# Layer 1's FFN: the sums of h move from GpSimd to VectorE, and the waits at the seams of the down projection move

**Profile.** The page is one execution under the profiler, slowest core; times in us unless marked ns, Lnnn a source line. Parts: engine busy times, 40 slices in busy tenths (PEclk is TensorE's granted clock), DMA queues, the critical chain, the costliest instruction groups (busy, mean ns, idle before and its releaser), DMA issues.

```text
span 2004.4 us, 31689 instructions
## 1 busy us (share of the span) xinstructions
PE 1904.9 (95%) x12738; PEld 1785.5 (89%) x12738; DVE 1313.2 (66%) x2088; ACT 628.3 (31%) x888; POOL 75.8 (4%) x100
## 2 busy tenths in 40 slices
PE   5999978999999999998999999999999899999998
PEld 4998757889999999997899899899898899899997
DVE  5977657687747765775655655655658746565666
ACT  1326733232212211214323323323323424243343
POOL 0001020000000000001010010010005100000000
PEclk8999988999999999999999999999999999999999
DMA  8521044324434443422221122121121232232222
GB/s 276 176 67 43 1 148 129 88 64 142 152 106 126 128 132 99 143 86 95 74 84 65 65 92 64 64 93 64 67 60 43 58 90 63 75 100 59 85 65 74
DMA packets 209453, 185.46 MB, mean 93 GB/s; under 512 B 10865, under 2 KB 190513, under 8 KB 209329
## 3 DMA queue, kind: packets, MB, share of 16 engines
q1 hardware_dynamic: 205408, 172.27, 27.9%
q0 software_dynamic: 3616, 11.29, 1.6%
q10 hardware_dynamic: 305, 0.10, 0.0%
HBM read 176.42 MB, written 7.21 MB: 92 GB/s over the span
## 4 chain that ended last, share of the span: by engine, by line
PE 80%; DVE 13%; ACT 3%; issue 2%; SPq 1%; DMA 1%; DVEq 0%; ACTq 0%
PE acc L660 48%; PE mix L1142 8%; PE acc L1236 4%; PE acc L1142 3%; PE acc L1267 2%; PE acc L1283 2%; DVE tbuf L2041 2%; DVE h_lo L1991 1%; DVE xT L2015 1%; PE mix L1256 1%; PE mix L751 1%; PE mix L1236 1%; DVE w_lo L1903 1%; PE mix L887 1%; SPq L457 1%
## 5 line engine op out<-in xcount | busy, mean ns | idle before, releaser
L660 PE MATMUL acc<-h_hi,w_hi 128*128 128x320 f32 x1504 | 349.7, 314 | 9.7 <-issue 3.5
L660 PE MATMUL acc<-h_lo,w_hi 128*128 128x320 f32 x1504 | 346.2, 312 | 5.5 <-DVE h_lo L1991 4.4
L660 PE MATMUL acc<-h_hi,w_lo 128*128 128x320 f32 x1504 | 345.3, 311 | 0.0
L1346 ACT ACTIVATE w_hi<-raw 128x2048 fp32r<-128x2048 f32 x80 | 153.0, 1914 | 408.1 <-PE acc L660 395.6
L1903 DVE TENSOR_TENSOR w_lo<-raw,w_hi 128x2048 fp32r<-128x2048 f32 x80 | 183.3, 2291 | 132.2 <-ACT w_hi L1346 129.2
L660 PEld LDWEIGHTS acc<-h_hi,w_hi 128*128 128x128 f32 x1504 | 252.5, 190 | 14.8 <-issue 11.4
L660 PEld LDWEIGHTS acc<-h_lo,w_hi 128*128 128x128 f32 x1504 | 253.2, 189 | 8.4 <-DVE h_lo L1991 6.6
L660 PEld LDWEIGHTS acc<-h_hi,w_lo 128*128 128x128 f32 x1504 | 254.1, 190 | 0.0
L2015 DVE SCALAR_TENSOR_TENSOR xT<-acc,mod,xT 128x128 f32<-128x128 f32 x336 | 127.0, 434 | 140.9 <-PE acc L660 136.5
L2041 DVE SCALAR_TENSOR_TENSOR tbuf<-ada_raw,scond,tbuf 128x256 f32<-128x256 f32 x392 | 172.7, 482 | 7.0
L660 PE MATMUL acc<-gq,w_hi 128*128 128x320 f32 x704 | 135.8, 310 | 9.8 <-DVE w_lo L2524 4.7
(11 more groups left out here) (434 smaller groups left out, 3741.0 us busy)
## 6 DMA issues: line engine op xcount, KB each, us to landing
ada_raw<-in_l_w_ada_dram SPq DMA_DIRECT2D x68, 512.0 KB, 4.7
raw<-in_l_w_in_dram SPq DMA_DIRECT2D x64, 512.0 KB, 4.5
raw<-in_l_w_gate_dram SPq DMA_DIRECT2D x44, 512.0 KB, 5.2
raw<-in_l_w_up_dram SPq DMA_DIRECT2D x44, 512.0 KB, 5.0
raw<-in_l_w_down_dram SPq DMA_DIRECT2D x32, 512.0 KB, 4.7
raw<-in_l_w_out_dram SPq DMA_DIRECT2D x24, 512.0 KB, 4.5
raw<-in_l_w_ada_dram SPq DMA_DIRECT2D x18, 512.0 KB, 4.6
raw<-in_l_w_down_dram SPq DMA_DIRECT2D x16, 384.0 KB, 3.7
```

The costliest lines, as they stand in the source:

```text
L660: last = mm(acc[:, 2 * r + b, 0:HALF], w[:, k * cols + col:k * cols + col + P], x[:, k, b * HALF:(b + 1) * HALF], start=(k == 0 and n == 0 ...
L1346: act(w_hi[s][:, :], raw[s][:, :], ACT.Copy).then_inc(S[f"w_hi{s}"], ac.up(f"w_hi{s}"))
```

**Starting point.**

- median of 3 runs: 2006.12 us (2004.9 to 2007.03)
- profiled execution: time, span: 2005.98 us, 2004.4 us
- granted TensorE clock, mean: 0.981
- busy: TensorE: 1904.9 us, 95%
- busy: VectorE: 1313.2 us, 66%
- busy: ScalarE: 628.3 us, 31%
- busy: GpSimd: 75.8 us, 4%
- share of the chain that ended last: TensorE, VectorE: 80%, 13%
- GpSimd's four sums of h: from, to: 1544.91, 1558.5 us

**Task.**

```python
def swiglu(h, w_gate, w_up, w_down):          # w_gate, w_up: 1024 x 2816; w_down: 2816 x 1024
    return (jax.nn.silu(h @ w_gate) * (h @ w_up)) @ w_down

h = rmsnorm(x, p["norm_ffn"]) * (1.0 + sc2) + sh2
x = x + g2 * swiglu(h, p["w_gate"], p["w_up"], p["w_down"])
return rmsnorm(x, final_norm)
```

**Change tried.** VectorE makes T1 to T4 (`t_sum`) in the order T3, T1, T2, T4 among its own work of the two plain tiles, and GpSimd's sums are gone. The parts of T3 and T2 are made before T1's, and T4's last. The first pair waits for two low parts before P6, for the third before P5. The wait for the acc banks moves from before a pair to before P7, each pair for its own bank. The first two tiles of each down projection are interleaved (`down_two`): all but the last FFN tile for both, then the last for both. VectorE's sums of weights for the next chunk's first pair are made in parts between the down projection's last tiles, and ScalarE's copy of P1 (`seed`) no longer waits for these tiles.

```diff
-        T_PLACES = [(HIGH_K, LAST_T), (LOW_K, LAST_T), (LOW_K, FIRST_T), (HIGH_K, FIRST_T)]
-        T_OF = dict(zip(("T3", "T1", "T2", "T4"), T_PLACES))
+        T_PLACES = [(HIGH_K, LAST_T), (LOW_K, FIRST_T), (LOW_K, LAST_T), (HIGH_K, FIRST_T)]
+        T_OF = dict(zip(("T3", "T2", "T1", "T4"), T_PLACES))
 # TensorE
+                def down_two(s, nf, cols, last_pair):
+                    r = [next_tile() for _ in range(2)]
+                    for ks in (range(nf - 1), range(nf - 1, nf)):
+                        for d in range(2):
+                            if d and ks[0] == 0:
+                                eng.wait_ge(S["bank_by_dve"], dve_at[last_pair, "C21"])
+                            for k in ks:
+                                if d == 0:
+                                    eng.wait_ge(S["gu_ready"], pe.next("gu_ready"))
+                                for n, (w, x) in enumerate(((w_hi[s], 0), (w_lo[s], 0), (w_hi[s], 1))):
+                                    for b in range(2):
+                                        last = mm(acc[:, 2 * r[d] + b, 0:HALF], w[:, k * cols + d * P:k * cols + (d + 1) * P],
+                                                  gq[:, k, x, b * HALF:(b + 1) * HALF],
+                                                  start=k == n == 0, stop=k == nf - 1 and n == 2)
+                            if k == nf - 1:
+                                last.then_inc(S[f"acc_ready{r[d]}"], pe.up(f"acc_ready{r[d]}"))
...
-                        eng.wait_ge(S["h_ready"], pe.next("h_ready", 3))
+                        eng.wait_ge(S["h_ready"], pe.next("h_ready", 2))
                     eng.wait_ge(S["bank_by_act"], act_at[i, "seed"])
                     product(Y_, "S2", "T2", False)
                     if i >= 2:
                         eng.wait_ge(S["bank_by_dve"], dve_at[i - 2, "C21"])
+                    if n < 2:
+                        eng.wait_ge(S[f"acc_free{r0 ^ i % 2}"], pe.now(f"acc_free{r0 ^ i % 2}"))
                     product(W_, "S3", "T3", True)
                     eng.wait_ge(S["bank_by_act"], act_at[i, "U2"])
+                    if i == 0:
+                        eng.wait_ge(S["h_ready"], pe.next("h_ready"))
                     product(Y_, "S1", "T1", False)
...
-                        for r in range(2):
-                            eng.wait_ge(S[f"acc_free{r}"], pe.now(f"acc_free{r}"))
...
-                        if n == 0 and f0:
-                            for r in range(2):
-                                eng.wait_ge(S[f"acc_free{r}"], pe.now(f"acc_free{r}"))
...
-                            if d == 1:
-                                eng.wait_ge(S["bank_by_dve"], dve_at[i - 1, "C21"])
+                            if d == 0:
+                                down_two(s, nf, cols, i - 1)
+                            if d < 2:
+                                continue
 # ScalarE
                         if f == 1:
+                            t_high(1)
                             t_high(2)
+                            seed(0)
                             t_high(3)
...
                             three_sums(0)
                             t_high(0)
-                            t_high(1)
-                            seed(0)
                     if f0:
                         seed(i)
+                        tile_of()
...
                                 three_sums(i)
-                            pass_tiles(cols // P)
+                                for _ in range(cols // P - 1):
+                                    ac.skip(f"acc_ready{tile[0] % 2}")
+                                    tile[0] += 1
+                            else:
+                                pass_tiles(cols // P)
 # VectorE (add_blocks is now the first sum alone, add_on the second, add_last the third; add_all all three)
+                def t_sum(n, a, b, op):
+                    ks, cols = T_PLACES[n]
+                    tt(h_full[:, ks, cols], h_full[:, a[0], a[1]], h_full[:, b[0], b[1]], op).then_inc(S["normed"], v.up("normed"))
...
                         if f == 1:
+                            t_low(0)
+                            t_low(1)
+                            add_last(0)
+                            t_sum(3, T_PLACES[1], T_PLACES[3], ALU.add)
                             t_low(2)
-                            t_low(3)
...
                             a11(0)
                             add_blocks(0)
+                            add_on(0)
                         gu_low(f)
                         if f == 0:
+                            t_sum(0, T_PLACES[2], T_PLACES[0], ALU.subtract)
+                            t_sum(2, T_PLACES[1], T_PLACES[2], ALU.subtract)
+                            eng.wait_ge(S[v.last], v.ended())
+                            t_sum(1, T_PLACES[0], T_PLACES[1], ALU.subtract)
+                            eng.wait_ge(S[v.last], v.ended())
                             three_low(0)
-                            t_low(0)
-                            t_low(1)
+                        else:
+                            t_low(3)
...
                             a11(i)
                             add_blocks(i)
-                            three_low(i)
                         for c in range(cols // P):
+                            if j == panels - 1 and not final:
+                                if c == 1:
+                                    add_on(i)
+                                    add_last(i)
+                                if c == min(2, cols // P - 1):
+                                    three_low(i)
                             into_x(1, 1, j * (cols // P) + c, squares=final, final=final)
 # GpSimd
-            eng.tensor_tensor(B22, B12, B22, ALU.subtract).then_inc(S["hf_ready"], po.up("hf_ready"))
-            eng.tensor_tensor(B12, B11, B12, ALU.subtract).then_inc(S["hf_ready"], po.up("hf_ready"))
-            eng.wait_ge(S["hf_ready"], KT + 2)
-            eng.tensor_tensor(B11, B22, B11, ALU.subtract).then_inc(S["hf_ready"], po.up("hf_ready"))
-            eng.wait_ge(S["hf_ready"], KT + 3)
-            eng.tensor_tensor(B21, B11, B21, ALU.add).then_inc(S["hf_ready"], po.up("hf_ready"))
```

More of the change, by code:

```diff
@@ L1151, in p1, with pair_of @@
                     product(XB[i % 2], "A11", "B11", True)
-                def pair_of(i, follows):
+                def down_two(s, nf, cols, last_pair):
[14 more added lines that the diff above has]
+                                last.then_inc(S[f"acc_ready{r[d]}"], pe.up(f"acc_ready{r[d]}"))
+                def pair_of(i, follows, n):
                     X_, Y_, W_ = XB[i % 2], YB[i % 2], WB[i % 2]
@@ L1196, in fast_ffn @@
                         pe.skip(f"w_lo{s}")
-                        if n == 0 and f0:
-                            for r in range(2):
-                                eng.wait_ge(S[f"acc_free{r}"], pe.now(f"acc_free{r}"))
-                        pair_of(i, n < fast - 1)
+                        pair_of(i, n < fast - 1, n)
                         i += 1
@@ L1206, in fast_ffn @@
                             d = j * (cols // P) + c
-                            if d == 1:
-                                eng.wait_ge(S["bank_by_dve"], dve_at[i - 1, "C21"])
+                            if d == 0:
+                                down_two(s, nf, cols, i - 1)
+                            if d < 2:
+                                continue
                             if d == KT - 1 and i < N_PAIRS:
                                 p1(i)
-                            tile_a(s, gq[:, :, 0, :], gq[:, :, 1, :], nf, c * P, cols, came="gu_ready" if d == 0 else None)
+                            tile_a(s, gq[:, :, 0, :], gq[:, :, 1, :], nf, c * P, cols)
             ffn(0)
@@ L1704, in t_high @@
                     ks, cols = T_PLACES[n]
-                    eng.wait_ge(S["hf_ready"], KT + n + 1)
+                    eng.wait_ge(S["normed"], ac.next("normed", (1, 2, 0, 1)[n]))
                     act(t_hi[:, ks, cols], h_full[:, ks, cols], ACT.Copy).then_inc(S["h_hi"], ac.up("h_hi"))
@@ L2463, in add_blocks, with add_on, add_last, add_all @@
                     eng.wait_ge(S[v.last], v.ended())
+                def add_on(i):
+                    s = slot_of(i)
+                    eng.wait_ge(S[v.last], v.ended())
                     tt(sums[:, 2, :], sums[:, 0, :], block(s, 2), ALU.add).then_inc(S["sums"], v.up("sums"))
-                    eng.wait_ge(S[v.last], v.ended())
+                def add_last(i):
+                    s = slot_of(i)
+                    eng.wait_ge(S["sums"], 2 * i + 1)
                     tt(sum4[:, :], sums[:, 2, :], block(s, 3), ALU.add).then_inc(S["sums"], v.up("sums"))
+                def add_all(i):
+                    add_blocks(i)
+                    add_on(i)
+                    add_last(i)
                 def three_low(i):
@@ L2563, in fast_ffn @@
                         if n < fast - 1:
-                            add_blocks(i + 1)
```

(10 more changed lines are left out.)

**Estimate beforehand.** TensorE was taken to set the time around the change; removing its waits gave 5.0 + 5.6 + 4.3 + 0.7 - 3.0 = 12.6 us less than 2006.1. Predicted: 1993.5 us, range 1990.5 to 1997.5.

**Effect.** New time over old: 0.9911, so faster.

The changed kernel takes 1986.52 us (median of 4 runs, 1985.51 to 1990.1) against 2005.51 us for the kernel before (4 runs, 2001.77 to 2007.03). The ratio is 0.9911, 95% interval 0.9893 to 0.993: 14 to 21 us less.

What follows compares the result with a forecast made beforehand.

Steps and rivals of the forecast that it cites:

- the opening: Before the first product of the factored part: of TensorE's 6.2 us wait, 5.0 us was expected back.
- slowed VectorE beside them by about 8 us: At the opening: three VectorE sums of weights slowed beside GpSimd's sums of h, about 8 us in all by estimate.
- way to the other side: GpSimd's contention not the cause, VectorE's chain 5.7 longer, third tiles waiting a full 1.4: 2008.2 us; chance of slower 0.02.
- the forecast: 3.7: At the opening: VectorE, with four sums of h added and one low part moved later, ready some 3.7 us sooner.
- Its 1.2 for what remains: At the opening: ScalarE's copy of the first product still comes late, leaving about 1.2 us of the 6.2 wait.
- four hand-overs: Where a down projection hands over to the next pair: four waits, all of their 5.6 us goes.
- three waits inside down projections: Inside the down projections: with VectorE's sums spread over tiles, all 4.3 us of three waits goes.
- waits for the last part of gq: TensorE's waits for the last part of gq: interleaving removes their 0.7 us.
- the third tile's waits: After the interleaved tiles, which end together: the third tile waits 0.6 us, five times, adding 3.0 us.

**Why the forecast had the direction and was too small.**

**The main cause.** TensorE is the engine that sets the time here, and the change removes its waits: 6.2 us before P6, the first product of the first factored pair, 5.6 us where four down projections hand over to the next pair, 4.3 us inside three down projections. The measure is the stretch of the trace that holds all that the change touches; it went from 447.15 to 429.80 us, 17.35 less. With the opening alone changed (the sums of h on VectorE, fewer low parts of these sums awaited, the first output bank awaited later) it was 6.89 us shorter than before, with the seams of the down projections alone changed 10.16; together 17.05. The measured times agree: 1986.52 us against 2005.51, ratio 0.9911, 14 to 21 us less.

**The step that failed.** The forecast priced each wait at its listed idle time and nothing behind it, and came to 12.6 us. The traces show that a wait costs more: 2.0 us of half clock behind the wait of 6.2 us, and about 0.25 us at every wait of 0.2 to 1.4 us.

**The opening: the mechanism held.** The forecast said that GpSimd's sums of h slowed VectorE beside them by about 8 us. With as much GpSimd work put back into the changed kernel, work that no early step needs, the stretch grew by 6.59 us and P6 waited 3.9 us again. So GpSimd's working at the same time cost by itself, with the new order and the two low parts kept. The forecast's way to the other side, that GpSimd wasn't the cause, is refuted by this. The rows of the kernel before show how the two engines meet, here two of GpSimd's sums of h and the two sums of weights that VectorE makes meanwhile (start, us, instruction):

```profile
1551.31 3.84 POOL L2827 TENSOR_TENSOR h_full<-h_full 128x1280 f32<-128x1280 f32 x1
1552.35 3.35 DVE L2464 TENSOR_TENSOR sums<-sums,raw 128x512 f32<-128x512 f32 x1
1555.22 3.31 POOL L2829 TENSOR_TENSOR h_full<-h_full 128x1280 f32<-128x1280 f32 x1
1555.73 3.35 DVE L2466 TENSOR_TENSOR sum<-sums,raw 128x512 f32<-128x512 f32 x1
```

GpSimd's sums end at 1555.15 and 1558.53, VectorE's at 1555.70 and 1559.08: 0.55 us behind, each time, where the instruction takes 0.69 alone. All eleven VectorE instructions that grew here and in the run with GpSimd's work put back end so, about 0.14 us less than their own time behind the end of a GpSimd instruction. So VectorE's instruction took its time behind the GpSimd instruction beside which it started, and not at a lower rate beside it. Three sums of weights grew so by 8.1 us in all, as forecast, and a low part of the weights ahead of them by another 1.0. The Trainium skill, "GPSIMD Engine Reference", section "Specifications", says that GpSimd shares its SBUF interfaces with VectorE and contends with VectorE instructions that have two SBUF inputs; the instructions that grew when GpSimd's work was put back (0.69 to 1.55 us, 0.82 to 1.87) all have two, so the trace agrees.

The order had its share too. In the kernel before, what ended the wait of 6.2 us was not a low part but VectorE's reading of the last plain tile (one that isn't factored), which freed an acc bank and stood behind all four low parts (releaser DVEq L2540). In the changed kernel VectorE frees that bank 21.0 us after the start of the stretch and not 25.6, 4.6 sooner (the forecast: 3.7), and TensorE starts P6 at 19.4, because it waits for the bank only before P7. Without the moved wait some 1.6 us of the 6.2 would have stayed (21.0 less 19.4), an estimate.

**The opening: a term was left out.** The forecast counted TensorE's 6.2 us of idleness and nothing behind it. TensorE's timeline of the kernel before, at P6:

```profile
1568.11 0.60 PE L1142 MATMUL mix<-t_hi,w_hi 128*128 128x320 f32 x1 [6.18 <-DVEq L2540]
1568.51 0.47 PE L1142 MATMUL mix<-t_hi,w_lo 128*128 128x320 f32 x1
1568.78 0.47 PE L1142 MATMUL mix<-t_lo,w_hi 128*128 128x320 f32 x1
```

Starts are 0.27 us apart where 24 matmuls in 3.52 us give 0.147. From 1568.1 to 1573.8 the granted clock was 0.62 of 2.4 GHz, and 0.50, the level of 1.2 GHz, in the first 3.5 us; before the idleness it was 1.00. P6 and the product behind it, P7, took 5.52 us (1568.11 to 1573.63), where two products at full clock take 3.52: 2.0 us lost. With 64 matmuls that nobody needs put into the wait, the granted clock stayed 1.00 and the same two products took 3.54. The Trainium skill, "TensorE: Matmul & The Clock Gate", section "What's actually happening", calls the throttled state the default, which activity releases; the run with the idle matmuls agrees. After the changed kernel's waits, 0.5 us at most outside the wait for weights, no product runs at half clock. So the opening is 6.2 + 2.0, less 0.7 us of small waits that appear inside the first pair and some 0.5 around them that no list shows, about 7.0; the forecast's gain of 5.0 lacked the 2.0. Its 1.2 for what remains came out in size, but by luck: it was to be P6 waiting for ScalarE's copy of the first product. That copy (ScalarE, 1555.0 to 1555.4) was done 4.4 us before P6 started without any wait; what remained is P5 and P3, two later products of the pair, waiting for their output bank to be read.

**The seams: each wait cost more than its idleness.** The forecast took 5.6 + 4.3 + 0.7 from the list of waits. The chain of the kernel before shows what follows a wait of 1.4 us:

```profile
1745.05 1.15 DVE xT L2015 x3
...
1746.34 2.00 PE mix L1142 x12
1748.35 1.76 PE acc L1142 x12
```

The first product takes 2.00 us and the next 1.76, though the granted clock is 1.00. This 0.24 us occurs at four hand-overs, and likewise 3.79 against 3.53 us at three tiles: about 1.7 us that no list of waits shows. TensorE's timeline around the same wait shows where it comes from:

```profile
1744.49 0.46 PE L660 MATMUL acc<-gq,w_hi 128*128 128x320 f32 x2
1746.34 0.39 PE L1142 MATMUL mix<-t_hi,w_hi 128*128 128x320 f32 x1 [1.40 <-DVEq L2018]
1746.57 0.31 PE L1142 MATMUL mix<-t_hi,w_lo 128*128 128x320 f32 x1
```

A matmul is recorded as 0.31 us long though in a stream the next one starts after 0.147, so two neighbours overlap by 0.16; the listed idleness begins only at the recorded end and misses that. And the second matmul starts 0.22 us behind the first and not 0.147; why it does is not shown. Counted from start to start, the wait of 1.40 us costs 1.63.

**The interleaving: right in kind.** The interleaved tiles end together, so the next tile waits for its bank. The forecast had this third tile wait 0.6 us five times, 3.0. It waits 0.5 at most, 2.1 in all by the list, but 3.4 counted from start to start; the 0.7 us of waits for gq, the gated features that the down projection multiplies, which interleaving removes, count 1.9 in the same way. With the two tiles one after the other the stretch was 1.53 us shorter, about their difference. Interleaving is a small loss inside the gain.

**The sum.** Counted from matmul start to matmul start in the two traces:

| term | forecast, us | measured, us |
|---|---|---|
| the opening | 5.0 | 7.1 |
| four hand-overs | 5.6 | 6.5 |
| three waits inside down projections | 4.3 | 5.1 |
| waits for the last part of gq | 0.7 | 1.9 |
| the third tile's waits | -3.0 | -3.4 |
| sum | 12.6 | 17.2 |

The stretch shrank by 17.35. (The opening alone gave 6.89 and not 7.1, since the three waits inside down projections were 0.2 us longer in that kernel.) The rest of the way to the measured 1986.5 us lies outside the FFN: the kernel before measured 2005.5 in the later comparison where the forecast began at 2006.1, and the unchanged part of the span took 1555.4 us after and 1557.3 before, inside the 1551 to 1561 that it showed over all kernels.

**What to carry to other kernels.**

Work that is moved to an idle engine is not free if that engine slows the busy one beside it: compare the durations of the same instruction in a stretch where the helper runs and in one where it rests (here 3.35 and 0.70 us) before believing in the overlap. A wait of the engine that sets the time costs its idleness and what follows it: read the first pieces behind it on the chain, since here a gap of 6.2 us cost 2.0 more at a lowered clock and a gap of 1.4 us cost 0.25 more. And when several small changes go in together, take each out alone, since one of them may be losing (here the interleaving of two tiles, 1.5 us).

**What the runs showed of the hardware that was not expected.**

- After 6.2 us of idleness TensorE's matmuls start 0.27 us apart for about 4 us and then return to 0.147. In the run with GpSimd's idle work the same followed 3.9 us of idleness (granted clock 0.68 in the 4.8 us behind it). Behind waits of 1.4 us it was 1.00.
- VectorE and GpSimd took turns, so that what VectorE lost is what the GpSimd instruction beside it still had to run. The same sum of 128x512 took 0.69 us alone, 1.55 beside subtractions of 128x640 and 3.35 beside sums of 128x1280, and ended 0.54 to 0.55 us behind the end of GpSimd's instruction in both cases. GpSimd lost likewise: its eight subtractions took from 1.26 to 2.38 us, the longest two beside VectorE's sums of h.
- VectorE's product of silu with an acc bank, which is an output bank of TensorE, took 0.82 us beside GpSimd's first sum of h and 0.81 alone.
- At full clock (granted 1.00) TensorE lost about 0.25 us at each wait of 0.2 to 1.4 us beyond the idle time that the profile lists.
